# Half of the expert down product as three split passes, second expert weights issued by ScalarE, Fourier units over three PSUM pairs, norm inputs loaded a stage earlier

### What does this kernel compute?

```python
DEPTH, SEQ, D_MODEL = 2, 1024, 1024
MOE_EXPERTS, MOE_HIDDEN, MOE_BLOCK, MOE_TOP_K = 32, 256, 128, 2

def expert_dispatch(xf, expert_idx, gates, w1, w3, w2):
    ...
    def run_block(args):                      # 128 rows of one expert
        xblk, e = args
        hid = jax.nn.silu(xblk @ w1[e]) * (xblk @ w3[e])
        return hid @ w2[e]                    # the down product
    yb = lax.map(run_block, (xb, block_expert)).reshape(p_rows, d)
    y_assign = yb[dest] * sg[:, None].astype(yb.dtype)
    return jnp.zeros((t, d), yb.dtype).at[st].add(y_assign)

def reference(x, norm_mix, norm_ffn, ...):
    for l in range(DEPTH):
        h = rmsnorm(x, norm_mix[l])
        if l % 2 == 0:
            x = x + diff_ssd_mixer(h, ...)    # attention and SSD heads
        else:
            x = x + fourier_mixer(h, w_fourier[i])
        h = rmsnorm(x, norm_ffn[l])
        x = x + hier_moe(h, ...)              # router, then expert_dispatch
    return x
```

### What was edited?

1. In the down product the first half of the hidden columns (`j = 0`) is computed in three passes over rounded parts: ScalarE rounds that half of w2 (`split_w2`), VectorE subtracts, VectorE makes both parts of the transposed hidden block. The second half stays a plain float32 product.
2. The whole output block is copied out of PSUM by ScalarE, where VectorE copied one half.
3. The loads of w2 are issued by ScalarE after that copy, not by SyncE.
4. The Fourier units go round three pairs of PSUM banks, where there were two.
5. Gain, router weights and router bias of the norm stage are loaded during the stage ahead of it (`NormInputs`; `following.load(sp)`), where the norm stage loaded them at its start.

```diff
-            unit_ps = lambda u: g.ps[:, 2 + 2 * (u % 2):4 + 2 * (u % 2), :]
+            unit_ps = lambda u: g.ps[:, 2 + 2 * (u % 3):4 + 2 * (u % 3), :]
...
-                wait(pe, flr, u - 1)
+                wait(pe, flr, u - 2)
+                if u == 2:
+                    pe.wait_ge(gd, 1)
...
 # norm_transpose, SyncE
-                sp.dma_start(gb[:], gain.partition_broadcast(P)).then_inc(gl, 16)
-                ... (router weights, router bias)
 # project_out, SyncE, behind the loads of w_out; combine_fourier, at the end
+                following.load(sp)
...
 # experts, SyncE
-            def down_w(k, s, m):
-                x = expert_of(k, m)
-                wait(sp, yr, k - 1)
-                load_w2(sp, e, x, s)
 # experts, TensorE
                 pe.wait_ge(w2l[s], 16 * (turn + 1))
+                pe.wait_ge(w2lr, k + 1)
                 for half in range(2):
-                    for j in range(2):
-                        last = nc.tensor.matmul(g.ps[:, 5 + half, :], hT[:, j, :], w2s[:, s, j, half * HALF:(half + 1) * HALF], start=j == 0, stop=j == 1)
+                    n = slice(half * HALF, (half + 1) * HALF)
+                    for m, (a, b) in enumerate(((hTh, w2h), (hTh, w2l_), (hTl, w2h))):
+                        nc.tensor.matmul(g.ps[:, 5 + half, :], a[:], b[:, n], start=m == 0, stop=False)
+                    last = nc.tensor.matmul(g.ps[:, 5 + half, :], hT[:], w2s[:, s, 1, n], start=False, stop=True)
 # experts, ScalarE
+            def split_w2(k, s, turn):
+                act.wait_ge(w2l[s], 16 * (turn + 1))
+                wait(act, yr, k)
+                nc.scalar.activation(w2h[:], w2s[:, s, 0, :], ACT.Copy).then_inc(w2hr, 1)
...
-                nc.scalar.activation(yb[:, s, 0:HALF], g.ps[:, 5, :], ACT.Copy).then_inc(yea, 1)
+                nc.scalar.activation(yb[:, s, :], g.ps[:, 5:7, :].rearrange("p a n -> p (a n)"), ACT.Copy).then_inc(yea, 1)
...
                 split_x(k + 1, 1 - s)
+                if not (isinstance(k, int) and k == 0):
+                    split_w2(k - 1, 1 - s, i - 1 + s)
                 if s == 0:
...
                     copy_y(k - 1, 1 - s, 16 * (i - 1 + s))
+                if s == 1:
+                    for_next(act, i, m, lambda: down_w(k + 1, 1 - s, m))
+                elif not (isinstance(k, int) and k == 0):
+                    down_w(k + 1, 1 - s, m)
 # experts, VectorE
-                nc.vector.tensor_copy(hT[:].rearrange("p j n -> p (j n)"), g.ps[:, 4, 0:2 * P]).then_inc(he, 1)
-            def copy_y(k, s, stored):
-                ...
-                nc.vector.tensor_copy(yb[:, s, HALF:], g.ps[:, 6, :]).then_inc(yed, 1)
+                nc.vector.tensor_copy(hTh[:], g.ps[:, 4, 0:P]).then_inc(hh, 1)
+                nc.vector.tensor_copy(hT[:], g.ps[:, 4, P:2 * P])
+                dve.wait_ge(hh, k + 1)
+                tt(nc.vector, hTl[:], g.ps[:, 4, 0:P], hTh[:].bitcast(F32), ALU.subtract).then_inc(he, 1)
+            def split_w2(k, s):
+                dve.wait_ge(w2hr, k + 1)
+                tt(nc.vector, w2l_[:], w2s[:, s, 0, :], w2h[:].bitcast(F32), ALU.subtract).then_inc(w2lr, 1)
...
                 split_x(k + 1, 1 - s)
+                if not first:
+                    split_w2(k - 1, 1 - s)
```

More of the change, by code:

```diff
@@ L116, in load, with __init__, norm_transpose @@
         self.n = len(pairs)
-def norm_transpose(nc, g, tag, gain, hT, h, order, blocked, stored=None, weights=None, router=None, fourier_weights=None):
+class NormInputs:
+    def __init__(self, nc, g, layer, ctx):
+        self.norm_done = ExitStack()
+        sb = lambda n, s, c=self.norm_done: c.enter_context(nc.sbuf_tensor(f"{n}_ffn{layer}", s, F32, side="right"))
+        self.nc, self.io, self.layer = nc, g.io, layer
+        self.bias = sb("router_b", [P, LOGITS], ctx)
+        self.gain, self.rw = sb("gain_b", [P, D]), sb("router_w", [P, KT, LOGITS])
+        self.gain_loaded, self.router_loaded, self.bias_loaded = g.norm_inputs_loaded[layer]
+    def load(self, sp):
+        io, layer = self.io, self.layer
+        sp.dma_start(self.gain[:], io["norm_ffn"][layer].partition_broadcast(P)).then_inc(self.gain_loaded, 16)
+        with self.nc.allow_non_contiguous_dma("router weights, rows of 4 and 32"):
+            sp.dma_start(self.rw[:, :, 0:GROUPS], io["router_group_w"][layer].rearrange("(p j) g -> p j g", j=KT)).then_inc(self.router_loaded, 16)
+            sp.dma_start(self.rw[:, :, GROUPS:], io["router_expert_w"][layer].rearrange("(p j) g e -> p j (g e)", j=KT)).then_inc(self.router_loaded, 16)
+        sp.dma_start(self.bias[:, 0:GROUPS], io["router_group_b"][layer].partition_broadcast(P)).then_inc(self.bias_loaded, 16)
+        sp.dma_start(self.bias[:, GROUPS:], io["router_expert_b"][layer].rearrange("g e -> (g e)").partition_broadcast(P)).then_inc(self.bias_loaded, 16)
+def norm_transpose(nc, g, tag, given, hT, h, order, blocked, stored=None, weights=None, router=None, fourier_weights=None):
     slots = h.shape[1]
@@ L130, in norm_transpose @@
         sb = lambda n, s: ctx.enter_context(nc.sbuf_tensor(f"{n}_{tag}", s, F32))
-        gb, junk, ss, rs = sb("gain_b", [P, D]), sb("squares", [P, D]), sb("sumsq", [P, T]), sb("rstd", [P, T])
-        gl, ssr, rsr = g.sem(f"gain_loaded_{tag}"), g.sem(f"sumsq_ready_{tag}"), g.sem(f"rstd_step_{tag}")
+        junk, ss, rs = sb("squares", [P, D]), sb("sumsq", [P, T]), sb("rstd", [P, T])
+        gb, gl, rw, rl = given.gain, given.gain_loaded, given.rw, given.router_loaded
+        ssr, rsr = g.sem(f"sumsq_ready_{tag}"), g.sem(f"rstd_step_{tag}")
         hr, tr = g.sem(f"h_ready_{tag}"), g.sem(f"h_transposed_{tag}")
         if router is not None:
-            rw, lt = sb("router_w", [P, KT, LOGITS]), sb("logits_T", [LOGITS, 2, 2 * P])
+            lt = sb("logits_T", [LOGITS, 2, 2 * P])
             lt_used = g.sem(f"logits_transposed_{tag}")
-            rl, lp, lc = g.sem(f"router_loaded_{tag}"), g.sem(f"logits_T_ready_{tag}"), g.sem(f"logits_T_copied_{tag}")
-            rgw = io["router_group_w"][router].rearrange("(p j) g -> p j g", j=KT)
-            rew = io["router_expert_w"][router].rearrange("(p j) g e -> p j (g e)", j=KT)
+            lp, lc = g.sem(f"logits_T_ready_{tag}"), g.sem(f"logits_T_copied_{tag}")
         by_feature = lambda t: g.ps[:, 2 * (t % 2):2 * (t % 2) + 2, :].rearrange("p a (j n) -> p (a j) n", n=P)
@@ L1134, in _, with project_out @@
                 normed_o(HEADS - 1)
-def project_out(nc, g, mixed, srcT):
+def project_out(nc, g, mixed, srcT, following):
     io = g.io
@@ L1223, in _, with route @@
                     add(t)
-def route(nc, g, layer, e, fw=None):
+def route(nc, g, layer, e, given, fw=None):
     io = g.io
@@ L1233, in route @@
         sb = lambda n, s, d=F32: ctx.enter_context(nc.sbuf_tensor(f"{n}_r{layer}", s, d))
-        rb = e.bias
         if fw is None:
@@ L1255, in route @@
         pair_cmp = sb("pair_cmp", [1, EXTRA // 2])
-        rl = e.bias_loaded
+        rl = given.bias_loaded
         vs, gd, ge_r = g.sem(f"dve_route_step_{layer}"), g.sem(f"softmax_in_{layer}"), g.sem(f"softmax_exp_{layer}")
@@ L1369, in on_vector @@
             cE = lambda v: v.unsqueeze(1).to_broadcast([P, T, EXPERTS])
+            dve.wait_ge(rl, 32)
             step(V.memset(gl[:], -BIG))
-            dve.wait_ge(rl, 32)
             lg = g.ps[:, 6, 0:T * NL].rearrange("p (t n) -> p t n", n=NL)
-            tt(V, gl[:, :, 0:GROUPS], lg[:, :, 0:GROUPS], rb[:, 0:GROUPS].unsqueeze(1).to_broadcast([P, T, GROUPS]), ALU.add)
-            step(tt(V, el[:], lg[:, :, GROUPS:], cE(rb[:, GROUPS:]), ALU.add))
+            tt(V, gl[:, :, 0:GROUPS], lg[:, :, 0:GROUPS], given.bias[:, 0:GROUPS].unsqueeze(1).to_broadcast([P, T, GROUPS]), ALU.add)
+            step(tt(V, el[:], lg[:, :, GROUPS:], cE(given.bias[:, GROUPS:]), ALU.add))
             for t in range(T):
@@ L1474, in expert_weights @@
     e.w2l = [g.sem(f"w2_loaded{s}_{layer}") for s in range(2)]
-    e.bias_loaded, e.fourier_stored = g.sem(f"router_bias_loaded_{layer}"), [g.sem(f"fourier_unit_stored{n}_{layer}") for n in range(2)]
+    e.fourier_stored = [g.sem(f"fourier_unit_stored{n}_{layer}") for n in range(2)]
     e.x0, e.routed, e.done = g.sem(f"x_block_cleared_{layer}"), g.sem(f"routed_{layer}"), g.sem(f"experts_done_{layer}")
@@ L1502, in experts @@
         xh, xlo = sb("xT_hi", [P, 2, KT, P], F32R), sb("xT_lo", [P, 2, KT, P], F32R)
-        sg, hid, hT = sb("silu", [P, 2, HID]), sb("hidden", [P, 2, HID]), sb("hiddenT", [P, 2, P])
+        sg, hid, hT = sb("silu", [P, 2, HID]), sb("hidden", [P, 2, HID]), sb("hiddenT", [P, P])
+        hTh, hTl = sb("hiddenT_hi", [P, P], F32R), sb("hiddenT_lo", [P, P], F32R)
+        w2h, w2l_ = sb("w2_hi", [P, D], F32R), sb("w2_lo", [P, D], F32R)
         yb = sb("y_block", [P, 2, D])
@@ L1510, in experts @@
         ht, he, yr = g.sem(f"hidden_transposed_{layer}"), g.sem(f"hiddenT_ready_{layer}"), g.sem(f"y_ready_{layer}")
```

(63 more changed lines are left out.)

### What did one profiled run look like?

The page is one execution under the profiler, slowest core; times in us unless marked ns, Lnnn a source line. Parts: engine busy times, 40 slices in busy tenths (PEclk is TensorE's granted clock), DMA queues, the critical chain, the costliest instruction groups (busy, mean ns, idle before and its releaser), DMA issues. The chain is left out here.

```text
span 1754.1 us, 21739 instructions
## 1 busy us (share of the span) xinstructions
PE 1501.5 (86%) x7021; PEld 1136.5 (65%) x7021; DVE 1049.2 (60%) x1535; ACT 779.6 (44%) x1343; POOL 358.4 (20%) x415
## 2 busy tenths in 40 slices
PE   5997994899999869887999999947974699999980
PEld 4796554789998758654677667624663577666750
DVE  4551892467767743155767676738346666776754
ACT  4334862355655642035555555511123355555530
POOL 2000001211111000011334334311010234433430
PEclk8998996999999989999999999976997799999995
DMA  5100003101000040096799999848033599999957
GB/s 191 37 19 0 1 1 95 37 1 37 1 1 1 1 193 1 16 343 261 294 355 364 357 350 356 343 156 335 1 107 149 187 350 358 358 365 352 356 206 292
DMA packets 87687, 316.93 MB, mean 181 GB/s; under 512 B 23180, under 2 KB 41269, under 8 KB 60478
## 3 DMA queue, kind: packets, MB, share of 16 engines
q1 hardware_dynamic: 67167, 274.02, 41.5%
q0 software_dynamic: 19296, 33.60, 5.1%
q10 hardware_dynamic: 1152, 8.39, 1.2%
HBM read 298.12 MB, written 54.53 MB: 201 GB/s over the span
## 5 line engine op out<-in xcount | busy, mean ns | idle before, releaser
L88 DVE TENSOR_TENSOR w_lo_e<-w_raw,w_hi_e 128x2048 fp32r<-128x2048 f32 x128 | 292.5, 2294 | 103.8 <-ACT w_hi_e L1698 103.8
L1698 ACT ACTIVATE w_hi_e<-w_raw 128x2048 fp32r<-128x2048 f32 x122 | 232.9, 1918 | 59.0 <-DMA w_raw<-in_expert_w 58.2
L1661 PE MATMUL ps<-w,hiddenT_e 128*128 128x512 f32 x512 | 235.5, 603 | 8.5 <-DVE hiddenT_e L1746 8.5
L1681 PE MATMUL ps<-w_hi_e,xT_hi_e 128*128 128x512 f32 x512 | 206.2, 403 | 0.0
L1681 PE MATMUL ps<-w_hi_e,xT_lo_e 128*128 128x512 f32 x512 | 200.3, 391 | 0.0
L1681 PE MATMUL ps<-w_lo_e,xT_hi_e 128*128 128x512 f32 x512 | 200.2, 391 | 0.0
L1661 PEld LDWEIGHTS ps<-w,hiddenT_e 128*128 128x128 f32 x512 | 98.7, 193 | 108.9 <-issue 104.1
L1606 POOL DMA_INDIRECT y_rows<-y_block_e,scatter_rows x64 | 64.9, 1014 | 356.5 <-DVE y_block_e L1751 322.2
L88 DVE TENSOR_TENSOR xT_lo_e<-ps,xT_hi_e 128x512 fp32r<-128x512 f32 x132 | 85.0, 686 | 69.5 <-ACT xT_hi_e L1704 69.5
L1709 ACT ACTIVATE y_block_e<-ps 128x512 f32<-128x512 f32 x64 | 38.2, 597 | 194.0 <-PE ps L1661 194.0
L887 PE MATMUL ps<-w_qkv_hi,hT_mix_hi 128*128 128x384 f32 x256 | 91.6, 358 | 26.6 <-DVE w_qkv_lo L88 26.6
(11 more groups left out here) (327 smaller groups left out, 2904.8 us busy)
## 6 DMA issues: line engine op xcount, KB each, us to landing
w_raw<-in_expert_w SPq DMA_DIRECT2D x128, 1024.0 KB, 14.0
w<-in_expert_w SPq DMA_DIRECT2D x64, 1024.0 KB, 8.9
h_rows<-h_ffn SPq DMA_DIRECT2D x16, 512.0 KB, 11.4
y_by_token_mix<-y_rows SPq DMA_DIRECT2D x8, 1024.0 KB, 12.4
w_fourier_dft<-fourier_rows SPq DMA_DIRECT2D x4, 2048.0 KB, 25.1
y_by_token<-y_rows ACTq DMA_DIRECT2D x8, 1024.0 KB, 10.1
w_qkv_raw<-in_w_in SPq DMA_DIRECT2D x12, 512.0 KB, 5.5
w_ssd_raw<-in_w_in SPq DMA_DIRECT2D x5, 1024.0 KB, 5.7
```

What stands on the lines that cost most here:

```text
L88: return e.tensor_tensor(out=out, in0=a, in1=b, op=op)
L1661: last = nc.tensor.matmul(g.ps[:, 5 + half, :], hT[:, j, :], w2s[:, s, j, half * HALF:(half + 1) * HALF], start=j == 0, stop=j == 1)
L1681: last = nc.tensor.matmul(g.ps[:, s, :], a[:, s, j, :], b[s][:, :, j, :], start=j == 0 and n == 0, stop=j == KT - 1 and n == 2)
L1698: nc.scalar.activation(wh[s][:, n, :, :], raw[:, s, n, :, :], ACT.Copy).then_inc(whr, 1)
```

### How long did it take before?

| | |
|---|---|
| median of 3 runs | 1756.59 us (1755.46 to 1759.59) |
| the profiled execution: time, span | 1755.9 us, 1754.1 us |
| TensorE busy, share of the span | 1501.5 us, 86% |
| VectorE busy | 1049.2 us, 60% |
| ScalarE busy | 779.6 us, 44% |
| 900 to 1000 us (experts, layer 0): TensorE, VectorE, ScalarE busy | 99.30, 70.73, 55.60 us |
| the same stretch: DMA share, GB/s, granted clock | 0.93, 360, 1.00 |
| w_raw (w1, w3) transfers: number, from issue to landing | 128, median 14.0 us |
| w (w2) transfers: number, from issue to landing | 64, median 8.9 us |

### Did it help?

New time over old: 0.9983, so close to no change.

The change made the kernel slightly faster: 1751.28 us median (1748.35 to 1756.14) against 1755.01 us for the kernel before (1751.68 to 1762.78), a ratio of 0.9983, 95% interval 0.9975 to 0.9991, or 3.0 us less (1.6 to 4.4); the medians lie 3.7 us apart. The profiled execution has a span of 1748.4 us against 1754.1.

What follows compares the result with a forecast made beforehand. The prediction took a loop through ScalarE's and VectorE's splits, 10.5 us a block against 10.19, to replace TensorE's bound. It summed 1756.6 + 19 - 9 to about 1766 us and predicted 1765 us, between 1735 and 1786.

Steps and rivals of the forecast that it cites:

- Fourier units: Before the experts: a third PSUM pair lets TensorE run ahead of ScalarE, about 1 us a unit over five, -5 us.
- norm inputs: Norm stage: the gain's arrival holds the norm; loading it earlier saves 2 us in each layer, -4 us.
- late transfers: Experts: w_raw loads, now issued without waiting for the step's w2, would arrive earlier and bring the w_lo pair closer together.
- TensorE's saving: Experts' down product: two of four float32 matmuls become six passes, 1.72 - 1.37 = 0.35 us less a block.
- loop through the splits: Experts: x transposes, x split, w2 rounding, w_hi, two w_lo, hidden block; 9.6 us before, 10.5 us with the rounding.
- copies of y: Experts: the copies of y and the issue of w2 were to fall while ScalarE has slack; no time was added.
- length of the loop: Experts: 10.5 us a block against 10.19, 0.3 us more over 62 steps, +19 us.
- The base: Experts before the change: 10.19 us a block, from 31 steps of layer 1 taking 315.96 us.
- the way to the other side: Experts: earlier w_raw, a closer w_lo pair, steps at 9.85 us; -21 - 9, 1727 us; faster by over 0.2% had 0.29.
- TensorE's bound: Experts: with the split passes TensorE alone could go at about 9.85 us a block, against 10.19 before.

### Why was the prediction wrong?

The prediction was 1765 us, slower by some 9; the kernel took 1751.28 against 1755.01, faster by 3.0 us.

**The main cause of the outcome.** The change joins one part that costs and two that gain, and they nearly cancel. Half of the down product as three split passes cost 17 us: with those passes and splits undone, and the copy of y halved between two engines again, the kernel took 1734.36 us beside 1753.93 for the kernel before (ratio 0.9887), and the step of the experts was 10.03 us instead of 10.28. Issuing w2 on ScalarE's queue gained 14 us when done alone (1740.25 beside 1753.67), and loading the norm inputs early with the third PSUM pair gained 5 us when done alone (1749.54 beside 1753.67). 17 - 14 - 5 is -2, measured -3.0; the 17 itself is the difference of two ratios (13 to 21 us by their intervals).

The 17 and the 14 go together. The late transfers and the longer loop hide in each other, as the step is as long as the longest of them and not as their sum: with w2 left on SyncE, passes, splits, norm and Fourier parts took 1754.28 beside 1753.93 us, so there the passes and splits cost about 5 us beside the 5 gained. Counted in this order the change is +5 - 5 and then 3 less for w2's queue, the same -3.

**That TensorE's saving is given back to a loop through the splits was right.** The prediction had the x split, the rounding of w2, `w_hi`, two `w_lo` and the hidden product as the loop that replaces TensorE. The chain of the changed kernel is that loop. Giving TensorE its plain product back, with all splits kept, left the step at 10.28 us; taking w2's splits away, with the passes kept, brought the step to 9.9 and the time to 1719.04 us beside 1753.67. The saving was sized right as well: 0.35 us were forecast, and fifteen steps of that last run take 9.69 to 9.72 us, 0.33 less than the 10.03 of the plain products. VectorE's part of w2's split, 1.23 us a step, is not in the loop: VectorE waits another 0.6 us for `w_hi` behind it. That the copies of y fall into ScalarE's slack was right too: behind them it waits 0.53 and 0.71 us for the x transposes.

**The length of the loop was the step that failed.** The prediction held that the loop through the splits takes 10.5 us against 10.19, 0.3 us more a block or 19 us in all. It added 1.63 + 1.03 + 0.96 + 1.94 + 4.58 + 0.41 = 10.55 us. One step of the changed kernel, from ScalarE's and VectorE's timelines:

```profile
1480.12 0.41 DVE L88 TENSOR_TENSOR hidden_e<-silu_e,ps 128x256 f32<-128x256 f32 x1
1482.05 1.09 ACT L1711 ACTIVATE xT_hi_e<-ps 128x512 fp32r<-128x512 f32 x2 [0.53 <-PE ps L1648]
1483.03 1.06 ACT L1716 ACTIVATE w_hi_e<-w 128x1024 fp32r<-128x1024 f32 x1
1483.98 3.74 ACT L1705 ACTIVATE w_hi_e<-w_raw 128x2048 fp32r<-128x2048 f32 x2
1485.94 4.49 DVE L88 TENSOR_TENSOR w_lo_e<-w_raw,w_hi_e 128x2048 fp32r<-128x2048 f32 x2 [0.60 <-ACT w_hi_e L1705]
1490.35 0.41 DVE L88 TENSOR_TENSOR hidden_e<-silu_e,ps 128x256 f32<-128x256 f32 x1
```

In it the same terms, from start to start, are 1.52 (end of hidden at 1480.53 to the x split at 1482.05) + 0.98 + 0.95 + 1.96 + 4.41 + 0.41 = 10.23 us, and 10.33 in the step beside it, where the first term is 1.62 and the others differ by a hundredth; the mean is 10.28. The main part, 0.17 us, is the pair of `w_lo`: I took twice the duration of 2.29, but the second starts 2.20 behind the first and the hidden product 2.21 behind that, so these instructions overlap their neighbours by some 0.08 us each. The kernel before shows the same where nothing is late: its two `w_lo` at 1389.01 span 4.49 us, not 4.58. The first two terms were 0.06 and 0.05 us too long. Over 62 steps the 0.27 us are 17 us.

**The base was too low.** I took 10.19 us from 31 steps that included the first, which takes 8.57 us, as both weights are already split and no down product runs in it; over the 30 steps from block 2 on the kernel before has 10.23 and 10.25. So the step grew by 0.03 to 0.05 us instead of 0.3, and the two stages by 1.4 and 1.7 us, 3.1 together, where +19 was forecast. Of the two mistakes the loop's length is the larger; rounding 10.55 - 10.19 down to 0.3 hid about 4 us of them. With 3.1 us lost in the stages and some 5 gained outside them, the kernel ended on the faster side: the mechanism stood, its size did not.

**The late transfers were judged in part.** The prediction named the early issue of w_raw as the way to the other side, at 1727 us, by way of a `w_lo` pair closer together and a step of 9.85. The early issue is real: ScalarE's wait for w_raw went from 58.2 us to none. But it did not shorten the loop below its 10.28 us, and the pair of `w_lo` came no closer than the 4.49 us that it takes wherever nothing is late. In the changed kernel it is worth at most some 3 us, since with w2 back on SyncE the kernel took 1754.28 beside 1753.93 and ScalarE waited 5.7 us for w_raw; the runs scatter by as much. What I had missed is that the kernel before was already slowed by it: its step of 10.23 is TensorE's 10.04 and 0.19 us of late transfers, so the comparison was never against TensorE's bound, and the 9.85 us given for TensorE with the passes is 9.70 by the runs.

**The norm inputs were sized nearly right, the Fourier units too high.** -4 was forecast for the norm inputs, and the two starts of the norm moved by 1.8 and 2.9 us, 4.7. Not all of it reaches the experts: in layer 1, where nothing else changed up to there, the way from the last addition to the first x split took 77.18 and 77.29 us in the two traces without the early loads and 74.94 to 75.39 in the six with them, 2.1 us less. For the Fourier units -5 was forecast. From the first h to the experts of layer 0 took 79.54 and 79.61 us in the two traces with two PSUM pairs, and 76.67 to 78.70, mean 78.06, in six with three: 1.5 us. A wait that took the place of the old one explains much of the rest. ScalarE's timeline before, around the third unit:

```profile
792.68 1.02 ACT L1334 ACTIVATE w_fourier_hi<-ps 128x1024 fp32r<-128x1024 f32 x1 [1.17 <-DMA fourier_rows<-w_fourier_lo]
```

and after:

```profile
789.78 1.02 ACT L1347 ACTIVATE w_fourier_hi<-ps 128x1024 fp32r<-128x1024 f32 x1 [2.63 <-DMA fourier_rows<-w_fourier_lo]
```

TensorE no longer waits 1.11 us for ScalarE before this unit, but ScalarE waits for the store that frees its own two buffers, 2.63 us instead of 1.17; over the eight units these waits are 3.33 us after and 1.17 before. I counted a microsecond for each unit and did not ask what the ScalarE side waits for.

**Bandwidth was no limit of either kernel.** With w2's splits left out behind the first block the DMA engines moved 372 GB/s over 100 us at a share of 0.99, against 360 at 0.93 and 0.94 before and after. There they had most likely become one: the gather of x took up to 16.0 us to land and most steps stayed near 10.0 us, where TensorE alone goes at 9.70. The Trainium skill, "DMA: Bandwidth & Descriptors", section "Specifications", gives an HBM limit of about 358 GB/s for a NeuronCore; by it the experts stage before would have stood at the limit and no reordering could have gained. On this single busy core the traces do not agree, and they decide. The same page's section "Bandwidth" has 425 GB/s for one core alone, which no stretch of 100 us here reached.

### What carries over to other kernels?

Add a loop from start to start, not from durations, and at every link take the step in which nothing waits: two overlaps of 0.08 us in each of 62 steps were 10 us here. Take the length of today's step from steps of the steady part alone. Before comparing a new bound with the step of today, ask what today's step is made of: 0.19 us of it were transfers held up behind another load's wait on the same issuing queue, and under the longer loop ScalarE's 58.2 us of waits for them shrank to 5.7 with nothing else done about them. And when a change joins several parts, measure each alone, and one of them on top of the others: this one held 19 us of gain and 17 of loss, and two of its parts were worth 14 and 17 us or 3 and 5, by which was counted first.

### What did the runs show of the hardware?

- An engine shown as busy for 100.00 us of 100 did not bound its stage: with the plain products put back the step stayed at 10.28 us, while the same plain products without the extra splits ran at 10.03 and also read 100.00. In the first, the two groups of transposes take 0.38 to 0.44 and 0.92 to 0.98 us in the chain, in the second 0.23 and 0.89: the waits stand inside the spans of the transposes, whose ends are modelled.
- The steps of the changed kernel alternate between 10.22 and 10.33 us in both layers, by buffer; the step follows when the x split starts after the hidden block, 1.52 and 1.62 us. In the chain 0.08 us of it are the pause between the hidden block and TensorE's transposes, 0.04 us in one and 0.12 in the other. Why the two buffers differ was not tried.
- `w_hi` of 128x2048 takes 1.92 us, but two in a row span 3.73 us and two `w_lo` of 2.29 span 4.49, an overlap of 0.1 us a pair.
- The gather of x, issued in the same place of every step, took from 7.2 to 16.0 us to land, in one and the same run (w2's splits left out behind the first block), as the stage went on; at 16.0 us TensorE's x transposes waited for it.
